# The first four row gathers of the last stage wait for the last weight pieces of a mixture-of-experts kernel

## The chip, the core and the metric

The kernel runs on one core of a Trainium2 chip. The metric is the device time of one execution in microseconds (us); of several executions the median counts.

The core has a matrix engine (TensorE, PE in the profile), VectorE (DVE), ScalarE (ACT), GpSimd (POOL) and SyncE (SP). Each runs its own list of instructions in order and waits for semaphores. 16 DMA engines move data between HBM and the core's memory. SP, ACT and POOL each issue transfers of their own: SP's are queue q1 in the profile, ACT's q10, POOL's q0.

## What is computed

One layer: RMSNorm, two attention branches with sigmoid gates, an output projection, and then a mixture of 32 experts, of which each of the 512 tokens uses two. Only the end concerns us here:

```python
top_v, top_i = lax.top_k(e_sel, TOP_K)              # two experts of each token
top_w = jax.nn.softmax(top_v, axis=-1) * g_w
...
hg = silu(t @ w_g[e]) * (t @ w_u[e])                # per expert, 1024 -> 256
out = out + (hg * combine) @ w_d[e]                 # 256 -> 1024
...
return rmsnorm(x + out, final_norm_g)
```

All is float32; x is 512 x 1024.

## The kernel before

**Stages.** Attention, gates and projection run first, then the router. The router gives each expert a chunk of 48 token slots; there are spare chunks for experts with more tokens. In the profiled execution none is used: POOL issues eight gathers of results and no more.

**Expert stage.** The 32 experts are worked on as 16 pairs p = 0..15 (the loop `for p in range(NP)` on each engine). The weights of one expert are six pieces of 512 KB: k = 0..3 hold gate and up, k = 4, 5 hold down. SP issues the pieces in the order pair, k, half of the pair (L351), 192 in all, into a ring of 39 buffers `raw`. Two neighbouring pieces share a semaphore, and `landed(eng, n)` (L207) waits until both have landed. `raw_of(NP - 1, 0, EP - 1)` is piece 190; its semaphore stands for pieces 190 and 191, the last two of the kernel.

For each pair PE runs `gate_up(p)` (L1280, four steps, each behind its `landed`), the transposes of the next pair's tokens (`tokens_T`), `hid_T(p)` and `down(p)` (L1302, two steps, for k = 4 and k = 5, each behind its `landed`). ACT and DVE work out the gated hidden rows between them (L641, L982, L984, L989), bring the result out of the accumulators into `y_sb` (L646, L995), and ACT stores it to `y_d` in HBM with two DMAs (L650). `y_st[b]` counts these stores, for even and odd pairs apart, and `stored(eng, b, pairs)` (L211) waits for them.

**Last stage.** Each token needs two rows of `y_d`, one from each of its experts. Of the two row numbers the smaller is k = 0 and the larger is k = 1. `outputs(k, i, rows)` (L434) is an indirect DMA of POOL that gathers 128 rows of 4 KB for token tile i into `y_g[:, k, i]`. POOL issues the four gathers of k = 0 when the stores of pairs 0 to 14 have landed, thus while pair 15 is still computed: the smaller row can't lie in pair 15's second half, and the gathers read only the first 30 chunks. Behind them on POOL stand a load of the number of spare chunks (L447), the wait for the store of pair 15, and the four gathers of k = 1.

DVE adds the rows to x (`add_expert`, L1014): first k = 0 for the four tiles, then k = 1 for the four tiles, each add behind its gather. Behind each add of k = 1 follow the squares on ACT (L488), 1/rms on POOL (L388, L389), the scaling on DVE (L702) and the output DMA on SP (L365).

Of the kernel before, what the change touches and what calls it, by code (L numbers as in the profile page):

```python
# [31 lines left out]
EP = 6  # L32
NP = NE // 2
# [8 lines left out]
def build(nc, x_in, pre_w, moe_w, gains, w_router, b_router, b_gate, t5_table, relpos, sinks, cst_in, onehot_in, out):  # L42
# [8 lines left out]
    with ExitStack() as ctx:  # L51
# [72 lines left out]
        def raw_of(p, g, k):  # L124

            return PP * p + (2 * k if k < 4 else 8 + 2 * (k - 4)) + g
# [80 lines left out]
        def landed(eng, n):  # L207

            eng.wait_ge(raw_in[n // 2 % TWOS], 32 * (n // 2 // TWOS + 1))

        def stored(eng, b, pairs):  # L211

            if pairs > 0:
                eng.wait_ge(y_st[b], 32 * pairs)
# [155 lines left out]
        def _(pool):  # L370
# [63 lines left out]
            def outputs(k, i, rows):  # L434
                n = NT * k + i
                pool.indirect_dma_start(out=y_g[:, k, i, :], out_offset=None, in_=y_d[0:rows],
                                        in_offset=bass.IndirectOffsetOnAxis(ap=row_i[:, n:n + 1], axis=0),
                                        bounds_check=rows - 1, oob_is_err=False).then_inc(yg_in[n], 16)

            pool.wait_ge(route_ok, 1)  # L440
            stored(pool, 0, NP // 2)
            stored(pool, 1, NP // 2 - 1)
            for i in range(NT):
                outputs(0, i, (NE - 2) * CH)

# [587 lines left out]
        def _(pe):  # L1033
# [100 lines left out]
            def score(w):  # L1134
                for g in range(2):
                    _, _, _, q, k, _, _, nk, cols, _, _, _, lead = unit(2 * w + g)
                    mm(bank[4 + g][:, cols.start:cols.start + nk - lead], q, k, True, True).then_inc(s_ps, 1)
# [298 lines left out]
```

## Time and profile before

| | us |
|---|---|
| median of 3 runs (659.00 to 661.97) | 661.26 |
| the profiled execution, time | 663.09 |
| the profiled execution, span in the trace | 661.3 |

The profile comes from one execution whose time is 1.8 us more than its span. Its clock of TensorE was 0.96 of full speed in the mean. Times in rows are microseconds from the start of the span unless ns is written. An entry with a q behind the engine's name (POOLq, ACTq, SPq) is that engine's sequencer, which issues DMAs. The time to landing of a DMA is counted from the start of its issue.

### The profile page before, as it was taken

How to read it: one execution, taken by the hardware profiler on the slowest of the kernel's cores; microseconds unless marked ns; L12 is line 12 of the kernel's file. 1: busy time of each engine (PE TensorE's matmuls, PEld its weight loads, DVE VectorE, ACT ScalarE, POOL GpSimd, SP SyncE). 2: the span in 40 equal slices, each digit the busy share in tenths (PEclk: the TensorE clock that was granted, in tenths of full speed). 3: DMA queues.
4: the chain of work that ended last, by engine and by line, in shares of the span. 5: the costliest groups of instructions: out<-in, count | busy, mean ns of one | idle time of the engine just before them, and what ended most of it. 6: DMA issues, size and time to landing. Idle time of an engine off the chain costs nothing.

```text
span 661.3 us, 7954 instructions
## 1 busy us (share of the span) xinstructions
PE 572.5 (87%) x2912; PEld 363.4 (55%) x2912; DVE 228.2 (35%) x520; ACT 199.9 (30%) x392; POOL 51.1 (8%) x71
## 2 busy tenths in 40 slices
PE   5999999999899999999999848999999877777730
PEld 3777888777566688788888734333333322222110
DVE  4313222455656713365635372111111111101136
ACT  5314322555556626512222611111111211011102
POOL 3301000000000000000000111000100100000134
PEclk9999999999999999999999957999999999999965
DMA  8696232200400252324498697999999999999955
GB/s 280 186 403 240 95 95 96 97 1 0 125 4 1 81 191 83 108 96 147 149 412 341 206 381 249 400 409 411 411 409 410 411 410 410 410 410 411 365 187 214
DMA packets 47332, 161.12 MB, mean 244 GB/s; under 512 B 6545, under 2 KB 7729, under 8 KB 47298
## 3 DMA queue, kind: packets, MB, share of 16 engines
q1 hardware_dynamic: 39506, 137.07, 55.0%
q0 software_dynamic: 5168, 15.21, 6.3%
q10 hardware_dynamic: 2624, 8.39, 3.2%
q8 instruction: 21, 0.34, 0.2%
q14 instruction: 13, 0.11, 0.0%
HBM read 149.61 MB, written 15.24 MB: 249 GB/s over the span
## 4 chain that ended last, share of the span: by engine, by line
PE 72%; DMA 15%; DVE 5%; ACT 3%; issue 2%; SPq 1%; POOL 1%; ACTq 0%; POOLq 0%; DVEq 0%
PE bank L1035 55%; DMA raw<-moe_w 12%; PE wide L1035 11%; PE bank L1147 2%; PE bank L1050 2%; DMA y_g<-y_d,ismall 1%; SPq L351 1%; DVE hidT L989 1%; PE bank L1299 1%; DMA xg<-h_d,ismall 1%; DVE hid L982 1%; DVE hid L984 1%; ACT sg L641 1%; DVE w_lo L692 1%; ACT hT_hi L494 0%
## 5 line engine op out<-in xcount | busy, mean ns | idle before, releaser
L1035 PE MATMUL bank<-raw,xT 128*64 128x512 f32 x512 | 118.7, 605 | 20.8 <-DMA raw<-moe_w 19.6
L692 DVE TENSOR_TENSOR w_lo<-raw_pre,w_hi 128x1024 fp32r<-128x1024 f32 x48 | 58.3, 1224 | 132.8 <-ACT w_hi L484 132.6
L1035 PE MATMUL bank<-w_hi,hT_hi 128*128 128x512 f32 x224 | 90.3, 403 | 2.5 <-issue 1.3
L1035 PEld LDWEIGHTS bank<-raw,xT 128*64 128x64 f32 x512 | 35.5, 139 | 101.0 <-issue 64.0
L1035 PE MATMUL bank<-w_lo,hT_hi 128*128 128x512 f32 x224 | 87.6, 391 | 0.0
L1035 PE MATMUL bank<-w_hi,hT_lo 128*128 128x512 f32 x224 | 87.5, 391 | 0.0
L484 ACT ACTIVATE w_hi<-raw_pre 128x1024 fp32r<-128x1024 f32 x50 | 52.4, 1058 | 109.7 <-PE bank L1035 74.6
L1035 PE MATMUL wide<-raw,hidT 128*64 128x512 f32 x256 | 60.2, 613 | 8.3 <-DVE hidT L989 8.3
L982 DVE TENSOR_TENSOR hid<-bank,sg 128x256 f32<-128x256 f32 x16 | 6.8, 425 | 132.5 <-ACT sg L641 132.5
L1035 PEld LDWEIGHTS bank<-w_hi,hT_hi 128*128 128x128 f32 x224 | 42.0, 188 | 14.4 <-issue 5.7
L1035 PEld LDWEIGHTS bank<-w_hi,hT_lo 128*128 128x128 f32 x224 | 42.1, 188 | 9.1
L1035 PEld LDWEIGHTS bank<-w_lo,hT_hi 128*128 128x128 f32 x224 | 42.1, 188 | 7.9
L1035 PE MATMUL bank<-hT_hi,w_hi 128*128 128x512 f32 x112 | 44.9, 401 | 1.4 <-ACT vaT L519 1.1
L1035 PE MATMUL bank<-hT_lo,w_hi 128*128 128x512 f32 x112 | 44.6, 398 | 0.0
L1035 PE MATMUL bank<-hT_hi,w_lo 128*128 128x512 f32 x112 | 44.6, 398 | 0.0
L641 ACT ACTIVATE sg<-bank 128x256 f32<-128x256 f32 x16 | 6.1, 384 | 126.9 <-PE bank L1035 126.9
L1035 PEld LDWEIGHTS wide<-raw,hidT 128*64 128x64 f32 x256 | 17.4, 139 | 40.8 <-issue 28.7
L995 DVE COPY y_sb<-wide 128x512 f32<-128x512 f32 x16 | 11.1, 692 | 61.7 <-PE wide L1035 61.7
L430 POOL DMA_INDIRECT xg<-h_d,ismall x16 | 16.0, 999 | 183.9 <-PE bank L1277 158.5
L646 ACT ACTIVATE y_sb<-wide 128x512 f32<-128x512 f32 x16 | 9.6, 597 | 65.4 <-PE wide L1035 65.4
L1035 PEld LDWEIGHTS bank<-hT_hi,w_hi 128*128 128x128 f32 x112 | 21.7, 194 | 8.1 <-ACT vaT L519 1.6
L552 ACT ACTIVATE sc_b<-sc_b,att 128x128 f32<-128x128 f32 (+3 forms) x32 | 17.7, 554 | 24.6 <-DVE att L753 24.6
(195 smaller groups left out, 707.0 us busy)
## 6 DMA issues: line engine op xcount, KB each, us to landing
raw<-moe_w SPq DMA_DIRECT2D x192, 512.0 KB, 15.5
raw_pre<-pre_w SPq DMA_DIRECT2D x50, 512.0 KB, 3.4
y_d<-y_sb ACTq DMA_DIRECT2D x32, 192.0 KB, 5.9
y_d<-zeros POOLq DMA_DIRECT2D x1, 4608.0 KB, 25.2
x<-x_in SPq DMA_DIRECT2D x4, 512.0 KB, 6.0
biasB<-diag_d SPq DMA_DIRECT2D x1, 2048.0 KB, 26.3
x<-x_in POOLq DMA_DIRECT2D x2, 1024.0 KB, 7.5
h_d<-h ACTq DMA_DIRECT2D x4, 512.0 KB, 8.1
```

The costliest lines, as they stand in the source:

```text
L351: sp.dma_start(raw[n % RAW][:, :], moe_w[NP * g + p, k]).then_inc(raw_in[n // 2 % TWOS], 16)
L430: pool.indirect_dma_start(out=xg[:, p % 2, :], out_offset=None, in_=h2_d, in_offset=bass.IndirectOffsetOnAxis(ap=gidx[:, p:p + 1], axis=0) ...
L484: act.activation(w_hi[s][:, :], raw_pre[s][:, :], ACT.Copy).then_inc(hi_done, 1)
L552: act.activation(sc, sc, ACT.Exp, scale=-1.0, bias=att[:, 0, u:u + 1], accum_out=att[:, 1, u:u + 1]).then_inc(p_ok, 1)
L641: act.activation(sg[:, :], bank[p % 2][:, 0:FF], ACT.Sigmoid).then_inc(sig_ok, 1)
L646: act.activation(y_sb[:, p % 2, 0:512], bank[6], ACT.Copy).then_inc(y_act, 1)
L692: dve.tensor_tensor(w_lo[s][:, :], raw_pre[s][:, :], w_hi[s][:, :].bitcast(f32), ALU.subtract).then_inc(lo_done, 1)
L982: dve.tensor_tensor(hid[:, :], b[:, 0:FF], sg[:, :], ALU.mult).then_inc(sil_ok, 1)
L995: dve.tensor_copy(y_sb[:, p % 2, 512:1024], bank[7]).then_inc(y_dve, 1)
L1035: return pe.matmul(dst, lhsT, rhs, start=first, stop=last)
L1050: ins = pe.transpose(bank[4 + m % 2][:, k * P:(k + 1) * P], src(4 * half + k), ident)
L1147: ins = pe.transpose(dst[:, kt * P:(kt + 1) * P], sc[:, kt * P:(kt + 1) * P], ident)
```

## The change

One wait is added on POOL, ahead of the four gathers of k = 0. No instruction is added beside it, none is removed, and the order on every engine stays. The first gather waits for `y_st[0]`, `y_st[1]`, `route_ok` and now also for `raw_in[15]`, which has 10 increments of 16 when pieces 190 and 191 have landed.

```diff
             pool.wait_ge(route_ok, 1)
             stored(pool, 0, NP // 2)
             stored(pool, 1, NP // 2 - 1)
+            landed(pool, raw_of(NP - 1, 0, EP - 1))
             for i in range(NT):
                 outputs(0, i, (NE - 2) * CH)
```

`landed` is the helper that PE uses already:

```python
def landed(eng, n):
    eng.wait_ge(raw_in[n // 2 % TWOS], 32 * (n // 2 // TWOS + 1))
```

## Rows read from the trace of the kernel before

**Rows 1.** The page: busy time of each engine, and DMA rate in 40 slices.

```profile
PE 572.5 (87%) x2912; PEld 363.4 (55%) x2912; DVE 228.2 (35%) x520; ACT 199.9 (30%) x392; POOL 51.1 (8%) x71
...
GB/s 280 186 403 240 95 95 96 97 1 0 125 4 1 81 191 83 108 96 147 149 412 341 206 381 249 400 409 411 411 409 410 411 410 410 410 410 411 365 187 214
```

**Rows 2.** Chain that ended last, stretch 580 to 662: start, duration, what.

```profile
609.26 15.84 DMA raw<-moe_w
...
625.14 1.96 PE bank L1035 x8
...
629.44 5.38 PE wide L1035 x16
...
634.84 0.70 DVE y_sb L995
...
635.96 2.69 DMA y_d<-y_sb
...
639.62 0.35 POOL y_g L436
...
642.97 6.63 DMA y_g<-y_d,ismall
```

**Rows 3.** Timeline of POOL, 560 to 662: start, duration, instruction [idle before, releaser].

```profile
625.38 0.99 POOL L436 DMA_INDIRECT y_g<-y_d,ismall  x1 [45.47 <-DMA y_d<-y_sb]
...
629.27 0.99 POOL L436 DMA_INDIRECT y_g<-y_d,ismall  x1 [0.30 <-issue]
639.62 1.75 POOL L436 DMA_INDIRECT y_g<-y_d,ismall  x1 [9.37 <-DMA y_d<-y_sb]
```

**Rows 4.** Timeline of SP, 614.3 to 616: the last piece's issue.

```profile
613.75 1.08 SPq L351 DMA_DIRECT2D raw<-moe_w  x1
```

**Rows 5.** DMA issues of 614.3 to 616: count, KB each, median us to landing.

```profile
raw<-moe_w SPq DMA_DIRECT2D x1, 512.0 KB, 16.6
```

**Rows 6.** Timeline of PE, 600 to 662: down(14), then weight loads of down(15).

```profile
613.24 3.65 PE L1035 MATMUL wide<-raw,hidT 128*64 128x512 f32 x16 [0.52 <-DVE hidT L989]
...
629.43 0.20 PEld L1035 LDWEIGHTS wide<-raw,hidT 128*64 128x64 f32 x4 [0.76 <-DVE hidT L989]
...
632.41 0.24 PEld L1035 LDWEIGHTS wide<-raw,hidT 128*64 128x64 f32 x2 [0.61 <-issue]
```

**Rows 7.** Windows: PE, PEld, DVE, ACT, POOL busy, granted clock, DMA share, GB/s.

```profile
616.00:620.00 4.00, 3.47 (x18) 0.93 (x16) 0.69 (x1) 0.60 (x1) 0.00 (x0) 1.00 1.03 410
...
624.00:626.00 2.00, 0.86 (x4) 0.34 (x6) 0.00 (x0) 0.00 (x0) 0.61 (x1) 1.00 0.76 307
626.00:628.00 2.00, 1.08 (x6) 0.14 (x2) 0.42 (x1) 0.38 (x1) 1.39 (x3) 1.00 0.69 203
628.00:630.00 2.00, 1.00 (x6) 0.48 (x8) 0.85 (x2) 0.00 (x0) 1.70 (x2) 0.99 0.95 358
630.00:632.00 2.00, 2.00 (x8) 0.58 (x6) 0.00 (x0) 0.00 (x0) 0.25 (x1) 0.50 0.99 358
...
634.00:636.00 2.00, 0.79 (x4) 0.00 (x0) 0.69 (x1) 0.60 (x1) 0.00 (x0) 1.00 0.04 16
```

**Rows 8.** DMA issues of 625 to 626, 629 to 630.5, 644 to 646.

```profile
y_g<-y_d,ismall POOLq DMA_INDIRECT x1, 6.0
...
y_g<-y_d,ismall POOLq DMA_INDIRECT x1, 5.9
...
y_g<-y_d,ismall POOLq DMA_INDIRECT x1, 6.8
```

**Rows 9.** Tile y_d, ACT's stores, 402 to 600: count, issue ns, landing.

```profile
L650 ACTq DMA_DIRECT2D y_d<-y_sb x26: 321/418/447, 417.0 to 584.4; - x26
...
DMA to landing us min/median/max: 5.1/5.9/7.2
```

**Rows 10.** Timeline of DVE, 624 to 662: the adds of k = 0, then k = 1.

```profile
636.83 4.87 DVE L1014 SCALAR_TENSOR_TENSOR x<-y_g,small,x 128x1024 f32<-128x1024 f32 x4 [1.30 <-issue]
644.97 1.28 DVE L1014 SCALAR_TENSOR_TENSOR x<-y_g,small,x 128x1024 f32<-128x1024 f32 x1 [3.26 <-DMA y_g<-y_d,ismall]
```

## The prediction

> **What bounds the kernel now.** I read the page first. PE is busy 87% of the span, and in the expert stage the DMA rate stands near 410 GB/s in slice after slice [rows 1]. So that stage is bound by the weight stream and by PE. The change doesn't touch it: the added wait stands behind the last gather of tokens on POOL, and POOL is 8% busy. Only the last 36 us matter, in which the 40 slices are too coarse. There I read the chain of waits, the timelines, the landing times, and the windows.
>
> The chain [rows 2] is this. PE gets the last gate/up weights at 625.10, works until 627.10, and starts down(15) at 629.44 behind DVE's hidT. down(15) ends at 634.81, DVE and ACT bring the result out, and ACT's second store DMA starts at 635.96 and lands 2.69 later, at 638.65. That landing releases the gathers of k = 1. The first of them starts at 639.62, and the third, started at 642.97, lands 6.63 later. Then come adds, squares and outputs, to 661.3. The gathers of k = 0, which the change delays, aren't in the chain. They start at 625.38, and the fourth at 629.27 [rows 3]. The first takes 6.0 to land and the fourth 5.9 [rows 8], so all are there at 635.2, ahead of the first add at 636.83 [rows 10].
>
> **Where the added wait ends.** The last weight piece is issued at 613.75 [rows 4] and takes 16.6 to land [rows 5]: 613.75 + 16.6 = 630.35. That is 4.97 us after the first gather of k = 0 starts. So the wait is real. Without the gathers beside them the last pieces land somewhat earlier. The DMA share falls from 1.03 (616 to 620) to 0.76 and 0.69 in 624 to 628, then rises again as the gathers run [rows 7]. I read this as most DMA engines having finished their weights while some still have a rest, which they then share with the gathers. Bounds for the landing in the changed kernel are 628.0, the end of the stretch in which the share is lowest, and 630.35, if the gathers take nothing from it. I take 630.0, nearer the landing that a row gives, and 0.1 for POOL to wake. The gathers then start at 630.1 instead of 625.38, a shift of 4.7 us (2.7 to 5.1).
>
> **What the gain could be.** The weights land sooner by 0.35 (0 to 2.35). Who waits for them? Only the second step of down(15). Its first weight load is at 632.41, and what ended the idle time before it is "issue", not a DMA [rows 6]. The pieces had been there since 630.35, 2.06 us ahead. PE ran at half clock then, 0.50 of full speed in 630 to 632 [rows 7]. With the full clock of down(14), 3.65 for the 16 records [rows 6], the second step would begin at 629.44 + 3.65/2 = 631.27, still 0.9 behind the landing. The first step is released by DVE's hidT, not by weights. So the gain is **0**. The last gate/up piece landed at 625.10, before the first gather started, so that part can't gain either.
>
> **What is queued behind the wait.** On POOL: three more gathers of k = 0, the load of the number of spare chunks, the wait for pair 15's store, and the gathers of k = 1. Four gathers need 629.27 + 0.99 - 625.38 = 4.88 us to issue, so they are out at 630.1 + 4.9 = 635.0 (633.0 to 635.4). That leaves 3.6 us before 638.65 for the load, and POOL isn't late for the store: **0**. Who waits for these gathers? DVE's adds of k = 0. Shifted by 4.7 the fourth lands at 635.2 + 4.7 = 639.9 and the first at 631.4 + 4.7 = 636.1. The four adds take 4.87, and from 636.83 they end at 641.70; if each waits for its gather, the last ends at 639.9 + 1.3 = 641.2, and even with 2 us more at 643.2. The first add of k = 1 starts at 644.97, after 3.26 us of idling [rows 10]. This delay is hidden: **0**. If that cover were gone, each us of landing past 643.7 would cost one.
>
> **What it costs: the store of pair 15.** Now the shifted gathers lie in the way of the chain. When ACT issues the store (635.6 to 636.0), the DMA engines are idle: share 0.04 in 634 to 636 [rows 7]. In the changed kernel the gathers move their 2.1 MB until 639.9. So the store runs beside gather traffic for 639.9 - 635.96 = 3.9 us. The trace doesn't show a store beside gathers alone. The bounds are the lone store, 2.69 [rows 2], and the stores beside the weight stream, a median of 5.9 (5.1 to 7.2) over 26 [rows 9]. The latter are loaded over their whole way, ours only until the gathers are done. So I go by progress: under load a store moves at 2.69 / 5.9 = 0.46 of its lone pace. In 3.9 us it does 3.9 x 0.46 = 1.8 us of its 2.69, and the remaining 0.9 at the lone pace. It lands at 639.9 + 0.9 = 640.8 instead of 638.65: **+2.2 us**. With the gathers done at 638.0 (landing bound 628.0 + 0.1, shift 2.7) it is 2.04 x 0.46 = 0.9, remaining 1.8, thus 639.8: +1.1. With 4.4 us of load at the worst row, 7.2 (pace 0.37), it is 1.6, remaining 1.1, thus 641.5: +2.8. At most it waits for all: it lands 2.69 behind 640.3, +4.3. Everything behind it is the same work in the same order, with nothing left to absorb the delay: gathers of k = 1, adds, squares, outputs.
>
> **Sum** against the profiled execution: gain 0, adds 0, POOL's issue 0, store +2.2, thus 663.09 + 2.2 = 665.3. The median of before stands 1.8 under that execution. The tail is the same work in both, so I put the shift on the median: 661.26 + 2.2 = **663.5**, 0.33% slower. A measurement of this kernel can tell about 0.5% (3.3 us) from no change, so this counts as "same".
>
> **Rivals.**
> 1. *The gathers are done before the store matters.* The fixed part of a gather may shrink with the weight stream gone: then four gathers, issued in 4.9 us, finish 2.9 to 3 us after the last issue, at about 638, and the store slips by 0 to 1.1. Time 661.3 to 662.4, say 661.8. For it: k = 0's gathers of before ran partly beside weights. Against it: the gathers of k = 1 had nothing beside them and the fourth still took 6.8 [rows 8]. The Trainium skill, "DMA: Bandwidth & Descriptors", section "Anatomy of one DMA", has about 2.0 us plus the bytes at 436 GB/s for such a DMA, from which I estimate 2.0 + 4.8 = 6.8 us for the four together, thus an end near 637 to 638. The rows speak against it, with 635.2 - 625.38 = 9.8 from first start to last landing.
> 2. *The store waits behind all gathers* (slower). Place: ACT's two DMAs at 635.6. If the engines hold the gathers' reads in front of it, or one lagging engine has the longest backlog, it lands 2.69 behind the last gather: +3.3 to +4.3, and up to 1 more where the gathers of k = 1 then find the backlog too. Time 664.6 to 666.6. It decides once the slip passes 3.3. For it: beside weights the median store is 3.2 late. Against it: the load ends within 4.4 us.
> 3. *Faster.* The second step of down(15) is fed earlier, or PE keeps its full clock. Price: at most the 5.38 - 3.65 = 1.7 us that the low clock took [rows 2, 6], thus 659.5. Against it: PE's idle stretch ahead of the drop, 627.10 to 629.44 with one short transpose in it, comes from the chain ACT, DVE, PE, in which no gather stands.
> 4. *The wait does nothing,* as the pieces land before pair 14's store does. Then 661.3. Against it: 630.35.
>
> **Chances.** Store slips by 1.1 to 3.3 (forecast): 0.52. Rival 1: 0.22. Rival 2: 0.18. Rival 3: 0.05, of which 0.03 past 0.5%. Rival 4: 0.03. Slower by over 0.5% holds rival 2 and a little of the forecast's edge, 0.20; same 0.77; faster 0.03. The range runs from 661.0, which takes in rivals 1 and 4, to 665.4, which takes in the forecast's bounds and the nearer part of rival 2. It leaves out about 2 in 10.
>
> **What would show it.** Right: the gathers of k = 0 start at 628 to 630.5, down(15) keeps its start relative to the last gate/up piece, ACT's store takes 4 to 5.5 us to land instead of 2.69, the adds of k = 0 are done ahead of k = 1's first landing, and everything behind the store is late by the same amount. Wrong: a store that lands in under 3.3 us (rival 1), or in 6 and more (rival 2); DVE waiting for a gather of k = 0 right ahead of the adds of k = 1, which would make DVE's order the bound; a DMA as releaser in down(15), which would mean that the gain term is not 0; or a first gather at 625.4 as before (rival 4).

## The result and the profile after

| | before | after |
|---|---|---|
| median of 20 executions (lowest to highest), us | 659.82 (657.35 to 661.98) | 662.92 (660.05 to 666.72) |
| the profiled execution, time and span, us | 663.09, 661.3 | 664.27, 662.4 |

The ratio is 1.0047, with a 95% interval of 1.0034 to 1.0060. The change costs 3.1 us (2.2 to 4.0); the forecast was 2.2. Against the 0.5% that the prediction named, the ratio stands just inside it.

Up to the last gate/up piece nothing moved. Chain that ended last, after, 580 to 663: start, duration, what. It answers to [rows 2].

```profile
608.26 15.81 DMA raw<-moe_w
...
624.11 1.96 PE bank L1036 x8
...
628.41 5.38 PE wide L1036 x16
...
634.93 6.52 DMA y_d<-y_sb
...
642.42 0.35 POOL y_g L436
...
644.07 5.17 DMA y_g<-y_d,ismall
```

down(15) starts 1.03 us earlier than in before's trace (628.41, not 629.44). The change has no part in that, as it acts only later. I compare with that start as zero. down(15) takes the same 5.38. The second store DMA of pair 15, called the store from here on, takes **6.52 instead of 2.69**, 3.83 more.

Timeline of POOL after, 600 to 650, which answers to [rows 3]:

```profile
629.98 0.99 POOL L436 DMA_INDIRECT y_g<-y_d,ismall  x1 [51.07 <-DMA raw<-moe_w]
...
633.86 0.99 POOL L436 DMA_INDIRECT y_g<-y_d,ismall  x1 [0.30 <-issue]
642.42 1.34 POOL L436 DMA_INDIRECT y_g<-y_d,ismall  x1 [7.58 <-DMA y_d<-y_sb]
```

Timeline of SP after, 613 to 616, and its DMA issues, which answer to [rows 4] and [rows 5]:

```profile
612.75 1.08 SPq L351 DMA_DIRECT2D raw<-moe_w  x1
...
raw<-moe_w SPq DMA_DIRECT2D x1, 512.0 KB, 16.3
```

The last piece lands at 612.75 + 16.3 = 629.05, which is 0.64 behind the start of down(15); in before it was 630.35 - 629.44 = 0.91. So it comes 0.27 us sooner. POOL's first gather stands 0.93 behind it.

Windows after, with the columns of [rows 7]:

```profile
624.00:626.00 2.00, 1.89 (x8) 0.48 (x8) 0.00 (x0) 0.00 (x0) 0.00 (x0) 1.00 0.68 274
626.00:628.00 2.00, 0.49 (x4) 0.20 (x2) 0.92 (x3) 0.38 (x1) 0.00 (x0) 1.00 0.25 102
628.00:630.00 2.00, 1.59 (x6) 0.58 (x8) 0.35 (x1) 0.00 (x0) 0.02 (x1) 0.79 0.03 10
...
634.00:636.00 2.00, 0.00 (x0) 0.00 (x0) 0.68 (x2) 0.40 (x1) 0.84 (x1) 1.00 0.96 317
```

This is what the wait does. From 626 to 630 the DMA engines stand nearly idle (share 0.25, then 0.03) while the last bits of weights trickle in. In before the gathers filled that stretch. When the store is issued, at 634.9, the share is 0.96, where it was 0.04 [rows 7].

The DMA view of a window tells whose packets moved (count, MB, share of the 16 engines): q0 are the gathers, q10 the two store DMAs. Before, 635.5 to 636.2 and 636.2 to 638.5; then after, 634.5 to 637.5 and 637.5 to 641.5:

```profile
DMA packets 0, 0.00 MB, mean 0 GB/s; under 512 B 0, under 2 KB 0, under 8 KB 0
q10 hardware_dynamic: 128, 0.39, 61.5%
...
q0 software_dynamic: 243, 0.88, 94.4%
...
q0 software_dynamic: 145, 0.51, 35.7%
q10 hardware_dynamic: 128, 0.39, 24.3%
```

With nothing else on the engines, the first packets of the store move about 0.7 us after its first DMA is issued (635.58). In the changed kernel none moves until 637.5, 2.9 us after the issue (634.58), while 0.88 MB of gathers pass. From there on store and gathers share the engines until both are done, near 641.

### The profile page after: what moved, and what is told of

Same layout as the page of the kernel before. It is cut to its first block, busy times and chain, and to the rows that moved or that the text cites. A ratio compares the mean times of both kernels' runs of the same rounds, so it can differ in the third digit from the quotient of the medians.

```text
span 662.4 us, 7955 instructions
## 1 busy us (share of the span) xinstructions
PE 571.6 (86%) x2912; PEld 363.2 (55%) x2912; DVE 228.3 (34%) x520; ACT 200.0 (30%) x392; POOL 51.4 (8%) x71
## 4 chain that ended last, share of the span: by engine, by line
PE 72%; DMA 15%; DVE 5%; ACT 3%; issue 2%; SPq 1%; POOL 1%; ACTq 0%; POOLq 0%; DVEq 0%
PE bank L1036 55%; DMA raw<-moe_w 12%; PE wide L1036 11%; PE bank L1148 2%; PE bank L1051 2%; SPq L351 1%; DMA y_d<-y_sb 1%; DMA xg<-h_d,ismall 1%; DMA y_g<-y_d,ismall 1%; DVE hidT L990 1%; PE bank L1300 1%; DVE hid L983 1%; DVE hid L985 1%; ACT sg L642 1%; DVE w_lo L693 1%
```

## The experiments

The theory (A in the expectations): the late gathers' traffic lies beside the store of pair 15, and the store's delay is the whole price. The rivals: the wait itself costs something, or any late gather costs its fixed price, or the store waits for all gathers, or in turn behind each of them.

### Where the wait ends: two earlier points

`e1_wait_gate_up` waits for the last gate/up pieces, `e2_wait_down_first` for the first down pieces. Each replaces the wait of the change by one line:

```diff
-            landed(pool, raw_of(NP - 1, 0, EP - 1))
+            landed(pool, raw_of(NP - 1, 0, 3))      # e1
+            landed(pool, raw_of(NP - 1, 0, 4))      # e2
```

> The same added wait on POOL, but on the last gate/up pieces (landed at 625.10 in the trace of before) instead of the last down pieces. Theory A (what costs is the store of pair 15 running beside the delayed gathers): the gathers start within 0.9 us of where they did, DMA traffic of theirs ends before the store is issued, the store takes 2.4 to 3.0 us to land and the time is that of before, 659.8 (within 1 us). Rival B (the wait itself, or the waking of POOL from it, costs on the path): the time rises by 1 us or more although the store still takes under 3 us.

Measured: ratio to before 1.0002 (0.9983 to 1.0021), no difference that can be told. Chain of e1, 600 to 665:

```profile
633.09 3.29 DMA y_d<-y_sb
```

The store took 3.29, a little over the 2.4 to 3.0 expected, as the fourth gather, started at 628.69, still had some traffic beside it. So one wait more on POOL has no price of its own that shows.

> The wait is on the first two down pieces of pair 15 (landed near 627.7 in the trace of before), so the gathers of k = 0 start some 3 us later than before, about 2.6 us earlier than in the change. Theory A: the gathers' last landing comes about 2 us behind the issue of the store, so the store takes 3.5 to 4.8 us; the time is 0.5 to 1.8 us over before. Rival B (a fixed price of a late start, whatever the overlap): the full 3.1 us of the change already here. Rival C (the store waits for all gathers in front of it): the store lands within 0.3 us of the last gather.

Measured: 1.0023 (1.0008 to 1.0038), 1.5 us. The store took 5.56, more than the 4.8 expected. Chain of e2, 600 to 665, and its timeline of DVE:

```profile
632.95 5.56 DMA y_d<-y_sb
```

```profile
637.91 1.28 DVE L1015 SCALAR_TENSOR_TENSOR x<-y_g,small,x 128x1024 f32<-128x1024 f32 x1 [0.20 <-DMA y_g<-y_d,ismall]
```

The fourth gather lands at 637.9 and releases its add at once; the store lands at 638.51, 0.6 later, so neither within the 0.3 of rival C nor a lone store's 2.69 behind it. With that landing the prediction's pace of 0.46 gives 4.95 x 0.46 = 2.3 us done under load and 0.4 left, 5.4 in all, near the 5.56. The price isn't fixed, as rival B has it: it grows with the point at which the wait ends (0.1, 1.5, 3.1 us).

### Where the wait ends: a later point

```diff
-            landed(pool, raw_of(NP - 1, 0, EP - 1))
+            pool.wait_ge(moe_used, MOE)
```

> The gathers of k = 0 wait until PE has finished down(15), so they start about 0.8 us before the store is issued, and their traffic begins about 2 us behind their start, when the store is nearly done. Theory A for the store: it lands in 2.7 to 3.5 us, as almost nothing runs beside it. But then the gathers of k = 1 start when those of k = 0 are about half through: eight gathers at 1.3 us of issue and some 1.7 us of traffic each end near 635 + 2 + 13.6 = 651, about the same as the four of k = 1 alone in before, or up to 2.5 us later; time +1 to +3. Rival C (the lateness of the gathers is what costs, in proportion to their start): 5 us more shift than in the change, so +5 us or more over before.

Measured: 1.0014 (0.9997 to 1.0031), 0.9 us, a little under the expected 1 to 3 and not told from nothing. The gathers start latest of all, and the time is under that of the change. The store took 3.1. So lateness is not what costs. Timeline of POOL in e3, 560 to 662:

```profile
631.34 0.99 POOL L436 DMA_INDIRECT y_g<-y_d,ismall  x1 [54.09 <-PE wide L1036]
...
641.04 0.99 POOL L436 DMA_INDIRECT y_g<-y_d,ismall  x1 [0.31 <-issue]
```

All eight gathers follow each other. The first one starts when the second store DMA is about to be issued, and its traffic comes when the stores are two thirds through: no packet of a gather moves before 633.3, when 0.28 of their 0.39 MB have moved. The last one starts 9.70 later, 10.6 behind the end of down(15) at 630.43. In a trace of before with the same 3.65 us for down(15) (e8, below) the last stands at 641.92, 9.5 behind the end at 632.45. That 1.1 us could be what e3 pays, but its chain doesn't run through the last gather: it runs through the landing of the second, at 638.45, and from there through DVE's adds, one behind the other. What the 0.9 us are made of stays open.

### The changed kernel once more

`e4_change_again` has no edit.

> The changed kernel once more, for a second trace of it. Theory A: the store of pair 15 takes 5.5 to 7 us to land again, its landing lies within 0.5 us of that of the last gather of k = 0, and the time is 3 us (2.2 to 4.0) over before. If the second half of the profile's account holds (the gathers of k = 1 are cheaper than in before by 1.7 us, because DVE has no adds beside their first issue and the traffic flows better), the first gather of k = 1 again takes 1.3 us rather than 1.75 to issue and their landings are under 6 us; if that was chance, they take 6.6 to 6.8 us again as in before and the time is 4 to 5 us over before.

Measured: 1.0044 (1.0027 to 1.0061), 2.9 us. Chain of e4, 600 to 665, then its timeline of DVE, 630 to 655:

```profile
628.07 3.68 PE wide L1036 x16
632.90 6.74 DMA y_d<-y_sb
```

```profile
638.93 1.28 DVE L1015 SCALAR_TENSOR_TENSOR x<-y_g,small,x 128x1024 f32<-128x1024 f32 x1 [0.48 <-DMA y_g<-y_d,ismall]
640.51 1.35 DVE L1015 SCALAR_TENSOR_TENSOR x<-y_g,small,x 128x1024 f32<-128x1024 f32 x1 [0.30 <-DMA y_g<-y_d,ismall]
...
645.03 1.28 DVE L1015 SCALAR_TENSOR_TENSOR x<-y_g,small,x 128x1024 f32<-128x1024 f32 x1 [3.17 <-DMA y_g<-y_d,ismall]
```

The store lands at 632.90 + 6.74 = 639.64, behind the third gather (638.9) and ahead of the fourth (640.5), 0.9 apart where at most 0.5 was expected. So it doesn't wait for all gathers. The adds of k = 0 end at 641.9 and DVE then idles 3.17: the cover that the prediction named holds. The second half of the expectation missed on both sides: the first gather of k = 1 took 0.98 to issue, neither 1.3 nor 1.75, and the landings reach 6.4, neither under 6 nor 6.6 to 6.8.

### Less traffic, none, or half of the gathers

`e5_half_rows`: each gather of k = 0 fetches 64 rows; the adds read x.

```diff
-                pool.indirect_dma_start(out=y_g[:, k, i, :], out_offset=None, in_=y_d[0:rows],
-                                        in_offset=bass.IndirectOffsetOnAxis(ap=row_i[:, n:n + 1], axis=0),
+                r = P if k else P // 2
+                pool.indirect_dma_start(out=y_g[0:r, k, i, :], out_offset=None, in_=y_d[0:rows],
+                                        in_offset=bass.IndirectOffsetOnAxis(ap=row_i[0:r, n:n + 1], axis=0),
```

> The change, but the four gathers of k = 0 fetch 64 rows each instead of 128, and the adds of k = 0 read x in their place (so the k = 0 rows don't enter the output, at the same time on VectorE). Same start, same number of DMAs, half the bytes. Theory A (the store goes at 2.69 / 5.9 of its lone pace as long as gather traffic lasts): the traffic of the gathers ends within 2 to 3 us of the last issue, at most 2 us after the store is issued; the store takes 3.0 to 4.5 us; time 0 to 1.5 us over before. Theory B (the store waits in turn behind each queued DMA, whatever its size): 5.5 us or more to land and 3 us over before.

Measured: 1.0021 (1.0001 to 1.0040), 1.4 us. Chain of e5, 600 to 665:

```profile
633.10 4.05 DMA y_d<-y_sb
```

The store took 4.05, 1.4 over the lone one where the trace of the change had 3.8. Same start and number of DMAs, half the bytes, about half the price. It is the traffic, and not the count of DMAs in the queues.

`e6_two_early`:

```diff
-            landed(pool, raw_of(NP - 1, 0, EP - 1))
             for i in range(NT):
+                if i == 2:
+                    landed(pool, raw_of(NP - 1, 0, EP - 1))
                 outputs(0, i, (NE - 2) * CH)
```

> The gathers of k = 0 for tiles 0 and 1 stay where before has them, and only those for tiles 2 and 3 wait for the last two pieces. Theory A: the traffic of the two late gathers ends about 6 us after the second's start, near 1.57 + 1.3 + 6 = 8.9 us behind the start of down(15), with the store issued 4.9 us behind it at full clock of TensorE (6.5 at the lower one): 2.4 to 4 us of load, so the store takes 4.0 to 4.9 us; time 1 to 2 us over before, between before and the change. Theory B (any gather behind the wait costs the full price): 3 us.

Measured: 1.0027 (1.0014 to 1.0041), 1.8 us, between before and the change, as theory A has it. But in its one trace the store took only 2.99 (chain of e6, 600 to 665), less than 4 to 4.9 and less than explains 1.8 us:

```profile
634.17 2.99 DMA y_d<-y_sb
```

That trace had the long down(15) of 5.35, which moves the store out of the traffic. That the other executions had a shorter one and a later store landing is likely, but no trace shows it.

`e7_no_k0` leaves the gathers of k = 0 out and keeps the wait. The adds read x and wait for no gather; the repeat of these gathers for spare chunks, which didn't run, is left out too:

```diff
             landed(pool, raw_of(NP - 1, 0, EP - 1))
-            for i in range(NT):
-                outputs(0, i, (NE - 2) * CH)
```

> The change without the four gathers of k = 0; the adds of k = 0 read x in their place (so the k = 0 rows don't enter the output) at the same time on VectorE. The wait stays on POOL. Theory A: the store has nothing beside it and takes 2.4 to 3.3 us, the rest of the tail is as in before, time within 1 us of before. If the k = 1 gathers of before were slowed by something left over from those of k = 0 the time falls under before by more than that. Rival (the wait itself, or the point at which POOL comes to its later instructions): 3 us over before although no gather is delayed.

Measured: 0.9983 (0.9968 to 0.9999), 1.1 us under before. Chain of e7, 600 to 665:

```profile
633.25 2.70 DMA y_d<-y_sb
```

With the wait in place and nothing to wait beside, the whole price is gone, and 1.1 us more. What that last 1.1 is stays open: the store of before takes 2.69 with or without these gathers.

`e8_before_again` is before, for a second trace.

> The kernel before once more, for a second trace. Theory A: the store of pair 15 lands in 2.4 to 3.3 us. For the gathers of k = 1: if 6.6 and 6.8 us for the third and fourth belong to this kernel they come again, and the first takes 1.75 us to issue; if they are chance they lie between 4.8 and 6 as in the changed kernel's trace.

Chain of e8, 600 to 665, then its tile y_g on POOL:

```profile
628.80 3.68 PE wide L1035 x16
633.63 2.69 DMA y_d<-y_sb
```

```profile
DMA to landing us min/median/max: 5.2/5.8/6.0
```

The store again takes 2.69. The landings of 6.6 and 6.8 in before's first trace didn't come again, so they don't belong to the kernel; they change from one execution to the next. The 1.75 us for the first issue came again.

### Does the price depend on when the store is issued?

down(15) took 5.35 us in five traces (before, after, e5, e6, e7) and 3.65 in five (e1 to e4, e8). `e9_before_filler` and `e10_change_filler` add transposes that nobody reads, where PE idles behind gate_up(15):

```diff
                 if p + 1 < NP:
                     tokens_T(p + 1)
+                else:
+                    for k in range(KT):
+                        pe.transpose(bank[4 + k // 4][:, k % 4 * P:(k % 4 + 1) * P], xg[:, p % 2, k * P:(k + 1) * P], ident)
```

> The kernel before, with eight more transposes of pair 15's tokens on PE behind gate_up(15), where the earlier pairs have those of the next pair's tokens; nobody reads them. They take 1.1 us in a gap of 1.4 us, so they delay nothing. In five of ten traces so far down(15) ran at the half granted clock and took 5.35 us rather than 3.65, after an idle stretch that no earlier pair has. Theory: with the gap filled the clock stays at 1.00 through down(15), which takes 3.65 us, and the time falls by the 1.7 us in about half of the executions, 0.85 us on the mean (0.1%, hard to tell from none). Rival: the clock drop has nothing to do with that gap and comes in about half of the traces as before.

Measured: 0.9998 (0.9984 to 1.0012), no gain. Timeline of PE in e9, 620 to 636:

```profile
625.42 1.10 PE L1331 MATMUL bank<-cst,xg 128*128 128x128 f32 x8
626.90 0.44 PE L1299 MATMUL bank<-cst,hid 128*128 128x128 f32 x2 [0.38 <-DVE hid L984]
627.85 3.65 PE L1035 MATMUL wide<-raw,hidT 128*64 128x512 f32 x16 [0.52 <-DVE hidT L989]
```

down(15) runs at full clock, and in e10 too. With two traces beside a half of ten this could be chance. The times lie closer together (658.94 to 660.56, apart from a single one of 764.8, against 657.85 to 662.35 of before beside it), but their median is the same.

> The changed kernel with the same eight transposes. At full clock the store of pair 15 is issued 1.7 us earlier, deeper in the traffic of the late gathers, so the change gains little from the faster down(15): in the traces with full clock the tail from the start of down(15) was 33.2 us with the change and 29.4 without, 3.8 more; with the half clock 34.0 and 31.9, 2.1 more. Theory A: this kernel is 3.3 to 4.2 us over e9, the store takes 6.5 to 7 us, and it gains 0 to 0.6 us on the change. Rival: the price of the change doesn't depend on when the store is issued: 3.0 us over e9 and 0.85 under the change.

Measured: 1.0040 (1.0026 to 1.0055) against before, thus 2.6 us, and 662.17 - 659.60 = 2.6 over e9. Chain of e10, 600 to 665:

```profile
632.25 5.22 DMA y_d<-y_sb
```

The store took 5.22 and not 6.5 to 7. My theory that full clock makes the change dearer (3.3 to 4.2) isn't borne out; the rival's 3.0 lies nearer, though 12 executions of each can't exclude 3.3. The theory had rested on two pairs of traces, in which the stretch behind the store differs by chance as much as what I read from them.

No version here that does the whole work beats before.

## Why the prediction was right, and where a step was wrong

**The wait is real, and nothing is gained.** Right. The weights land 0.27 us sooner against a forecast 0.35. In the second step of down(15) no DMA ended an idle time, and down(15) takes 5.38 in both. One reading was off: its 16 weight loads are 8 for each step, and 8 stand ahead of the one at 631.55, so in before the second step begins there and not at 632.41. The pieces had landed 1.2 us ahead of it, not 2.06, and 1.25 ahead after. Timelines of weight loads, before 628 to 635 and after 628 to 634:

```profile
631.55 0.24 PEld L1035 LDWEIGHTS wide<-raw,hidT 128*64 128x64 f32 x2 [0.61 <-issue]
630.30 0.24 PEld L1036 LDWEIGHTS wide<-raw,hidT 128*64 128x64 f32 x2 [0.61 <-issue]
```

**POOL and the adds are covered.** Right. The fourth gather lands at 633.86 + 7.6 = 641.5 and its add starts at 641.62; it ends 4.4 us ahead of the first add of k = 1 at 647.26. Timeline of DVE after, 612 to 663:

```profile
641.62 1.28 DVE L1015 SCALAR_TENSOR_TENSOR x<-y_g,small,x 128x1024 f32<-128x1024 f32 x1 [0.94 <-DMA y_g<-y_d,ismall]
...
647.26 1.28 DVE L1015 SCALAR_TENSOR_TENSOR x<-y_g,small,x 128x1024 f32<-128x1024 f32 x1 [4.36 <-DMA y_g<-y_d,ismall]
```

**The store pays.** The cause was right: e1 to e7 show a price that follows the traffic beside the store. Its size was too small. The term said 2.2 us, with the store landing in 4.9. It took 6.52, 6.74 and 5.22 in the three traces with the change's wait, 3.5 more than 2.69 on the mean. The step that failed is the end of the gathers' traffic, put at 639.9. On the scale of before it was 641.5 + 1.03 = 642.5, 2.6 later, of which
- 0.9 is the start. I let POOL's first gather row start 0.1 behind the landing. It starts 0.93 behind it. For the gathers of k = 1 it is the same, 642.42 - 641.45 = 0.97 behind the store's landing, and the chain there shows work of POOL's sequencer. My 625.38 for before had that already in it.
- 1.7 is the landing of the fourth gather, 7.6 where I had carried over 5.9. It shares the engines with the store, as the store does with it: in 637.5 to 641.5 the gathers' share is 35.7%, in 634.5 to 637.5 it was 94.4%. I slowed the store for the traffic and not the traffic for the store. How much of the 1.7 is sharing is not shown, as gathers of k = 1 with nothing beside them took up to 6.8 too [rows 8].

The even pace under load isn't what happens either. DMA views in steps of 0.25 us show two parts: a wait until the first packet of the store moves, and a slower transfer behind it. From the first DMA's issue the wait is about 0.7 us in before, 2.9 in after and e2, 1.5 in e4 and 1.1 in e10. From the first packet to the landing it is about 2.4 us in before, 4.0 in after, 3.0 in e2, 5.6 in e4 and 4.5 in e10. So a sum by the pace can meet the total, as in e2, though the store doesn't move at that pace.

With load over its whole way the rule of the pace gives 5.9, still under the 6.5 and 6.7 of two traces. The median of stores beside weights is not a ceiling for stores beside gathers.

**The rivals.** That the gathers are done early is out: 641.5 - 629.98 = 11.5 us from first start to last landing. Its reason held for the first gather alone, which landed in 4.3 us where it took 6.0 beside weights. The Trainium skill, "DMA: Bandwidth & Descriptors", section "Anatomy of one DMA", led to an estimate of 6.8 us for the four; the rows are 9.8 and 11.5, and the measurement decides. The rival of the full price (+3.3 to +4.3) had the size right for two of three traces (3.83 and 4.05; the third 2.53), and a store of 6 us and more was the prediction's own sign for it. Its mechanism, landing 2.69 behind the last gather, is refuted: with the change's wait the store lands with the fourth gather or ahead of it, and in e2 0.6 behind it. But a part of it is there: the store does wait while gathers move, 2.9 us until its first packet in after where it is 0.7 alone, but not until all have moved. By the rule of the Trainium skill that an engine goes round between its queues packet by packet (same page, section "Queues, rings and completion order"), each of the two store DMAs has some gather traffic ahead of it, and neither all of it nor none. The traces agree: in after 0.88 MB of gathers move before the store's first packet and 0.51 MB beside it, and in e4 the store lands between the third and the fourth gather.

**The sum.** In the two single traces the loss is only 662.4 - 661.3 = 1.1 us. The 3.83 of the store are offset by 1.03 from an earlier start of down(15) and by 22.65 - 20.95 = 1.7 behind the store's landing (661.3 - 638.65 and 662.4 - 641.45). The latter is for the most part chance: in e4 and e8 that stretch is 21.7 and 21.9, in e10 and e9 22.2 and 22.4, so the mean of three is 0.7 shorter with the change, and whether that is real stays open. Taken over several traces, from the end of down(15) to the end: 26.5, 25.8 and 26.3 (before, e8, e9) against 28.6, 29.6 and 28.6 (after, e4, e10), 2.7 more, which stands beside 3.1, 2.9 and 2.6 measured.

**What was luck.** The forecast of 663.5 lies only 0.6 from the 662.92 measured, because the median of before that it was added to, 661.26 of 3 runs, came out as 659.82 over 20. From there the same 2.2 give 662.0, 0.9 too little. And the store itself slipped by more than the 1.1 to 3.3 of the forecast in two of three traces; that the time over 20 executions stayed inside, by other executions or by the shorter stretch behind the store, no step of the forecast had foreseen.

## What to carry to other kernels

To hold back a transfer so that it doesn't disturb another, look at what it runs beside afterwards: here the wait helped weights that were already 0.9 us or more ahead of their use, left the DMA engines nearly empty for 4 us, and pushed four gathers onto a small store on which the end hangs. A transfer off the critical path still belongs where the path has no DMA of its own. When a shifted transfer and a critical one overlap, slow both in the estimate and let the critical one first wait behind what is queued, and take a start that is carried over from a row with the time that the engine needs between release and row.

## What the runs showed of the hardware that was not expected

- The end of the weight stream trails off on its own. In after no gather runs before 630, and from 626 to 628 the DMA engines are 0.25 busy, yet the last piece lands at 629.05 only. In e7, without any such gather, the share falls in the same way. That reads as a few engines behind the others, though the share is a mean over all 16, and the trailing isn't the gathers' doing. Windows of e7:

```profile
622.00:624.00 2.00, 1.57 (x8) 0.49 (x8) 0.00 (x0) 0.00 (x0) 0.00 (x0) 1.00 0.78 315
624.00:626.00 2.00, 0.60 (x4) 0.20 (x2) 0.85 (x2) 0.38 (x1) 0.00 (x0) 1.00 0.30 123
626.00:628.00 2.00, 1.48 (x8) 0.59 (x8) 0.42 (x1) 0.00 (x0) 0.00 (x0) 0.87 0.06 23
```

- The second of two stores of 192 KB takes 2.7 us to land with no other traffic, 4.05 beside half-size gathers, and 5.2 to 6.7 beside full ones. Part of that is a wait before its first packet, which grows from 0.7 us to as much as 2.9.
- The same last 16 records of PE took 5.35 us in five traces and 3.65 in five, with the same idle stretches ahead of them (1.40 and 0.52 in e4 and in e5). In the long ones the granted clock falls to 0.50, the lower of its two levels, for most of their length; in the short ones it stays at 1.00.
- An indirect DMA occupies POOL for 0.99 us. The first one of k = 1 took 1.75 in both traces of before and in e9, 1.90 in e10 and 1.52 in e7, each with DVE's adds beside it, but only 1.17 in e1 with adds beside its whole length, and 0.98 in e4, where an add ran beside it as well and itself took 1.35 instead of 1.28. Without an add beside it none took more than 0.99. That one slows the other is a reading, not tested.
